# Folding the closing modulation sums of two feed-forward parts on VectorE

**Profiler page.** The page is one execution under the profiler, slowest core; times in us unless marked ns, Lnnn a source line. Parts: engine busy times, 40 slices in busy tenths (PEclk is TensorE's granted clock), DMA queues, the critical chain, the costliest instruction groups (busy, mean ns, idle before and its releaser), DMA issues.

```text
span 3029.2 us, 38342 instructions
## 1 busy us (share of the span) xinstructions
PE 2828.1 (93%) x14064; PEld 2236.0 (74%) x14064; DVE 2201.4 (73%) x2255; ACT 1273.3 (42%) x1447; POOL 181.2 (6%) x327
## 2 busy tenths in 40 slices
PE   1699999998889989999999998999889999999998
PEld 1577888876765868888888886444768888888886
DVE  7599989886882868888888885299756655555565
ACT  2356744336983454333333334201345333333333
POOL 0012211132231000000000000000000000000000
PEclk8799999999999999999999998999999999999998
DMA  9777787667654959888898983544256666656663
GB/s 399 286 252 274 280 301 255 203 208 222 207 166 170 376 197 356 334 302 339 326 344 334 347 334 117 167 152 153 70 179 251 203 201 206 208 202 214 207 205 114
DMA packets 322176, 731.65 MB, mean 242 GB/s; under 512 B 48128, under 2 KB 64336, under 8 KB 293648
## 3 DMA queue, kind: packets, MB, share of 16 engines
q1 hardware_dynamic: 316256, 709.85, 66.4%
q0 software_dynamic: 5808, 20.35, 1.9%
HBM read 710.45 MB, written 19.69 MB: 241 GB/s over the span
## 4 chain that ended last, share of the span: by engine, by line
PE 81%; DVE 9%; ACT 4%; DMA 3%; issue 2%; DVEq 0%; SPq 0%; ACTq 0%
PE psg L733 44%; PE psg L739 22%; PE psg L720 7%; DMA aring<-in_ada_w 2%; DVE wlo L1181 2%; PE pst L710 1%; PE psn L1034 1%; DVE cv L1424 1%; PE psn L1144 1%; DVE y L1725 1%; ACT rv L2109 1%; DVE aacc L1299 1%; PE psn L760 1%; DMA wraw<-d_rr 0%; PE psn L710 0%
## 5 line engine op out<-in xcount | busy, mean ns | idle before, releaser
L1849 ACT ACTIVATE whi<-wraw 128x2048 fp32r<-128x2048 f32 x400 | 766.4, 1916 | 1180.7 <-PE psg L739 1057.1
L1181 DVE TENSOR_TENSOR wlo<-wraw,whi 128x2048 fp32r<-128x2048 f32 x400 | 916.6, 2292 | 456.0 <-ACT whi L1849 455.4
L733 PE MATMUL psg<-whi,h_hi 128*128 128x512 f32 x2304 | 725.2, 396 | 23.1 <-DVE h_lo L1805 13.2
L733 PE MATMUL psg<-whi,h_lo 128*128 128x512 f32 x2304 | 714.6, 391 | 0.0
L739 PE MATMUL psg<-wlo,h_hi 128*128 128x512 f32 x2304 | 572.3, 391 | 7.9 <-DVE wlo L1181 7.9
L733 PEld LDWEIGHTS psg<-whi,h_hi 128*128 128x128 f32 x2304 | 431.4, 189 | 115.3 <-issue 25.7
L739 PEld LDWEIGHTS psg<-wlo,h_hi 128*128 128x128 f32 x2304 | 433.8, 188 | 99.4 <-DVE wlo L1181 9.3
L733 PEld LDWEIGHTS psg<-whi,h_lo 128*128 128x128 f32 x2304 | 436.0, 189 | 92.3
L1191 DVE SCALAR_TENSOR_TENSOR aacc<-aring,cond,aacc 128x2048 f32<-128x2048 f32 x150 | 351.9, 2346 | 6.2 <-DMA aring<-in_ada_w 5.8
L720 PE MATMUL psg<-wraw,aring 128*128 128x512 f32 x512 | 221.1, 592 | 0.0
L733 PE MATMUL psg<-whi,g_hi 128*128 128x512 f32 x704 | 219.5, 393 | 0.0
(11 more groups left out here) (316 smaller groups left out, 2336.8 us busy)
## 6 DMA issues: line engine op xcount, KB each, us to landing
aring<-in_ada_w SPq DMA_DIRECT2D x192, 1024.0 KB, 7.4
wraw<-in_ffn_in_w SPq DMA_DIRECT2D x176, 1024.0 KB, 6.9
wraw<-in_gdn_in_w SPq DMA_DIRECT2D x96, 1024.0 KB, 5.3
wraw<-in_ffn_out_w SPq DMA_DIRECT2D x88, 1024.0 KB, 5.2
wraw<-in_cf_pw_w SPq DMA_DIRECT2D x48, 1024.0 KB, 5.3
wraw<-in_gdn_out_w SPq DMA_DIRECT2D x32, 1024.0 KB, 8.7
rr_even<-d_rr SPq DMA_DIRECT2D x8, 1024.0 KB, 6.6
wraw<-d_rr SPq DMA_DIRECT2D x8, 1024.0 KB, 5.7
```

Source lines behind the costliest of these rows:

```text
L733: mm(ps[:, t, 0:width], a[:, kc, t * P:(t + 1) * P], wh, start=first and j + n == 0, stop=False)
L1181: tt(wlo[:, j % 2, :], wraw[:, j % 4, :], whi[:, j % 2, :].bitcast(F32), SUB).then_inc(w_lo, 1)
L1849: av(whi[:, j % 2, :], wraw[:, j % 4, :], ACT.Copy).then_inc(w_hi, 1)
```

**Starting point.**

| what | us |
| --- | --- |
| median of 3 runs (3026.4 to 3035.09) | 3030.74 |
| profiled execution, its own time | 3030.81 |
| its span | 3029.2 |
| TensorE matmul busy | 2828.1 (93%) |
| VectorE busy | 2201.4 (73%) |
| ScalarE busy | 1273.3 (42%) |
| GpSimd busy | 181.2 (6%) |
| low part of the last gated block, second part: start, duration | 2987.47, 1.22 |
| low part of a weight just before it: start, duration | 2985.26, 2.29 |
| transposition of the partials on VectorE elsewhere, median of one | 2.305 |
| their reduction elsewhere, median of one | 2.275 |
| four additions of `mod_fold` elsewhere, together | 0.71 |

**Reference program.**

```python
for i in range(DEPTH):
    mod = (cond @ ada_w[i] + ada_b[i])[:, None, :]
    sh1, sc1, g1, sh2, sc2, g2 = jnp.split(mod, 6, axis=-1)
    ...
    h = rmsnorm(x, norm_w[i, 2]) * (1 + sc2) + sh2
    gate, up = jnp.split(h @ ffn_in_w[i], 2, axis=-1)
    h = (jax.nn.silu(gate) * up) @ ffn_out_w[i]
    x = x + (1 + g2) * rmsnorm(h, norm_w[i, 3])
```

**Change tried.** At the end of both feed-forward parts the closing sum of `g2` no longer goes through `fin` and `mod_add`. VectorE transposes the partials and reduces them behind the low part of the second output weight, TensorE folds them with one matmul behind the second output tile, and `mod_fold` and `cw_col` stand behind the second `y_sum`. `g_low` of the last group comes ahead of the low part of the second output weight. The low parts of the third and fourth weight stand ahead of the first `y_sum` and right behind it.

```diff
 # TensorE
-                def outs(n, S, par, g, gpar):
+                def outs(n, S, par, g, gpar, after=None):
                     for j in range(4):
                         sl(S + j, (par + j, gpar + j), g + j, [range(4)], g_hi, g_lo,
                            ready=lambda _: (g_lo_ok, GRP * f + n + 1))
+                        if after:
+                            after(j)
...
                 turn(GRP - 1)
-                pe.wait_ge(mod_ok, 10 + f)
-                fin(176 + 16 * f, aacc3[:, 0, :])
-                outs(GRP - 1, s0 + 2 + 6 * (GRP - 1), 0, g0 + 8 + 12 * (GRP - 1), 0)
+
+                def closing(j):
+                    if j == 1:
+                        pe.wait_ge(mod_ok, 10 + f)
+                        fold_parts(14 + 2 * f)
+                outs(GRP - 1, s0 + 2 + 6 * (GRP - 1), 0, g0 + 8 + 12 * (GRP - 1), 0, closing)
...
 # VectorE
                 lo(gl, g0)
                 mul(GRP - 1, Sl - 1, gl)
+                g_low(GRP - 1)
                 lo(gl + 1, g0 + 1)
-                g_low(GRP - 1)
-                mod_add(11 + f, 5 + 6 * f)
-                cw_col(1 + 2 * f, 11 + f)
+                blocks = hf3[:, :, :, :].rearrange("p a b t -> p (a b t)")
+                turn_parts(176 + 16 * f, aacc3[:, 0, :], blocks)
+                sum_parts(blocks, 13 + 2 * f)
+                lo(gl + 2, g0 + 2)
                 for j in range(4):
                     y_sum(Sl + j, gl + j + 1, j, j, GRP - 1)
-                    if j < 2:
-                        lo(gl + j + 2, g0 + j + 2)
+                    if j == 0:
+                        lo(gl + 3, g0 + 3)
+                    if j == 1:
+                        mod_fold(11 + f, 5 + 6 * f)
+                        cw_col(1 + 2 * f, 11 + f)
                     if j == 2:
                         dve.wait_ge(cw_land, 16 * (2 * f + 2))
                         for n in range(3):
```

**Forecast.** The prediction took TensorE to bound the two feed-forward ends and VectorE to set the tail. Small TensorE gains against the wait for the column at both ends gave about 25 us of loss: 3055 us, range 3046 to 3062.

**After the run.** Run time went up by 0.86%.

The kernel became slower. After the change it takes 3059.27 us (median of 4 runs, 3056.11 to 3062.65), before it 3030.94 us in the same series. The ratio is 1.0086, with a 95% interval from 1.0074 to 1.0098: 28.3 us more. The profiled execution took 3062.65 us, with a span of 3061.0 us.

The account below looks back on a forecast made before the run.

Parts of the forecast that it names:

- The path: Both feed-forward ends: closing matmuls leave TensorE's path, but VectorE's scaling waits for the column, ahead of the last y addition.
- The size: Last y addition 11 to 14 us later at the second end, 13 to 15 at the first; about 25 us in sum.
- the second addition ended: Second feed-forward end: in the new order the second y addition ends near 3004.4 to 3007.2 us.
- the column took: Second end, behind the second y addition: the fold and the column add 1.0 us, before 0.5 us for the issue.
- from the write's issue to the read's: Second end: the column's trip to DRAM and back takes 10.15 us from issue to issue.
- the read landed: Second end: the column's read lands 7.5 us after its issue in the median, at 3023.6 to 3026.4 us.
- the pace of the matmuls: Matmuls behind the one-column ones could run at full pace, winning another 1.4 us (first end) and 2.9 us (second).
- The earlier start of TensorE: After the last gated block TensorE resumes perhaps 1.4 us earlier at the first end and 3 us at the second.
- the way to a gain that the prediction named: Both ends: column's trip covered, scaling does not wait, earlier start and most pace kept: 3024 us; faster by over 0.3%: 0.03.

**Why the prediction was right.**

The main cause of the loss of 28.3 us is that the scaling column now starts its trip through DRAM behind the second output tile instead of ahead of the first, and VectorE waits for it, 15.2 us at each of the two ends. Moving the column alone in the old kernel, with nothing of the fold, took 3059.34 us, as the whole change took 3059.27; keeping the whole change but computing the column early (of another, ready modulation vector) took 3032.22 us, beside 3032.81 us for the kernel before on that chip.

An end is here the time from the start of VectorE's last gated product to the start of the last addition to `y`, and all parts of the two ends come from one profiled execution of each kernel.

- **The path.** The prediction was that the closing matmuls leave TensorE's path, but that VectorE's wait for the column sets both ends, since the scaling that needs it stands ahead of the last addition to `y`. The trace has just this: at the second end the fourth output tile is complete at 3032.75 us and its addition starts at 3047.67 us.
- **The size.** The second end was forecast to lose 11 to 14 us and lost 12.45; the first 13 to 15 us and lost 14.41. The loss was put at about 25 us, though these two ranges add up to 24 to 29 us, and is 26.9 us at the ends. The terms behind it held less exactly, and partly cancel, which is luck: at the second end the second addition ended 24.3 us behind the start of the gated product, forecast 21.2 to 24.0; from there the column took 0.7 us for four additions and 0.2 us for itself, forecast 1.0 together; from the write's issue to the read's it took 9.94 us, forecast 10.15; and the read landed after 6.2 us, forecast 7.5.
- **What was left open and did not come: the pace of the matmuls.** The prediction held it possible that the sixteen matmuls behind the pause would run at full pace once the one-column matmuls were gone, worth 1.4 and 2.9 us. They did not. From start to start of the next group they took 6.59 us at the second end (3007.46 to 3014.05), against 6.48 before, and 5.35 at the first, against 5.18. The clock that they had is in the rows below.
- **The earlier start of TensorE came, and is small.** TensorE starts the first output tile 4.84 us behind the start of the gated product at both ends, instead of 5.90 and 7.79 us: 1.1 and 2.9 us earlier, forecast 1.4 and 3. With the column taken off the path, 0.7 and 2.4 us of it arrive at the last addition.
- **What the prediction did not name.** Part of the column's lateness comes from the low part of the fourth weight, which now stands ahead of the second addition and holds it back by 4.25 us at the second end. Whether the forecast counted this, its text doesn't say. Where only the column was moved, this low part stands ahead of the column too, so no run tells what the change would cost without it.
- **What the prediction did not have.** 2.3 us between the two ends, in a stretch that the change doesn't touch: from the last addition of the first end to the last gated product of the second. It is 1121.8 us after the change, 1121.8 us in the change with the column early and 1121.7 us in the change with the fold one output tile earlier, but 1119.8 us where the column alone was moved and 1119.55 us before. These 2.3 us take back most of the 3.1 us that the ends win once the column's trip is covered, so the way to a gain that the prediction named, 3024 us with a covered trip, would not have come either: the pace that it counts on did not come, and the kernel with the early column was 0.6 us under the kernel before, which the interval of the ratio (0.9989 to 1.0008) doesn't tell from nothing.

The Trainium skill, "DMA: Bandwidth & Descriptors", section "Anatomy of one DMA — SWDGE (gpsimd) path", gives a DMA issued by GpSimd a fixed cost of about 2.0 us plus its bytes at 436 GB/s. By that the write of 8 KB would be about 2.0 us and the read of 1 MB about 4.4 us, an estimate worked out from that page, and the trip of 16.2 us would have been over nearly 10 us earlier. At the two ends the traces here have 9.5 to 11.8 us from the write's issue to the read's and 5.5 to 8.7 us for the read, so the measurement decides; the write scatters each partition's 16 values over DRAM, 128 values apart, and no run here varied that.

For the pace, the stretches of TensorE's work at the second end of the kernel before (the one-column matmuls, then the sixteen behind them; length, busy time of the five engines, granted clock, DMA share, GB/s):

```profile
2985.46:2991.04 5.58, 5.58 (x35) 5.58 (x33) 3.22 (x2) 1.02 (x1) 0.00 (x0) 0.61 0.01 3
2991.04:2997.30 6.26, 6.26 (x17) 4.91 (x18) 0.35 (x2) 0.00 (x0) 1.16 (x1) 0.53 0.15 1
```

and the answering stretches of after (from the gated product to the first output tile, then the sixteen matmuls and the first two low ones):

```profile
3002.62:3007.46 4.84, 1.09 (x9) 0.89 (x9) 2.60 (x3) 2.94 (x2) 0.00 (x0) 0.93 0.00 0
3007.46:3014.30 6.84, 6.84 (x18) 5.35 (x19) 6.56 (x3) 0.00 (x0) 0.00 (x0) 0.55 0.00 0
```

In the sixteen matmuls the granted clock falls to 0.53 and 0.55, close to the lower of its two levels, 1.2 of 2.4 GHz, in both. Before, TensorE was busy by its records all through the 5.58 us of one-column matmuls, and the clock was at 0.61 in them already. After, it worked 1.09 us, on eight transposes, in 4.84 us, and the clock fell just behind. At the first end it was 0.71 in the sixteen matmuls before (1840.19 to 1845.37 us) and 0.68 after (1841.82 to 1847.17 us). So the one-column matmuls did not keep the clock up there, and taking them away did not bring it back.

**What to carry to other kernels.**

Taking work off the engine that bounds a stretch helps only if its result is not needed soon: before a sum is moved later, follow what hangs on it to the end, here two DMAs of 16 us together, and compare the place where its last consumer waits. In the kernel before the trip was over only 0.9 and 3.2 us ahead of that consumer, and the column was moved by about 17 us. A wait in an engine's order also holds up the instructions behind it that don't need what it waits for; the last addition to `y` lost over 12 us to a column that it does not read.

**What was not expected of the hardware.**

The stretch between the two feed-forward ends is 2.3 us longer after the change. These 2.3 us lie in two groups of matmuls behind pauses of TensorE in the convolution part. The first is 24 records of matmuls against ones, which started behind the same wait of 1.99 us in both kernels. The stretch of it before, then after (length, busy time of the five engines, granted clock, DMA share, GB/s):

```profile
2113.35:2120.06 6.71, 6.71 (x24) 5.71 (x25) 6.58 (x18) 3.21 (x2) 0.00 (x0) 0.78 0.43 175
```

```profile
2130.43:2138.62 8.19, 8.19 (x25) 6.74 (x26) 8.06 (x21) 3.22 (x2) 0.00 (x0) 0.64 0.35 144
```

The same work took 1.5 us more, at a granted clock of 0.64 instead of 0.78, in a part of the program whose code is the same. The same records took 8.2 us with the whole change and the column early and 8.1 us with the fold one output tile earlier, at 0.64 and 0.65, and 6.8 us where the column alone was moved, at 0.77. The other 0.7 us come at the first weight tile behind the layer norm, whose sixteen matmuls start 1.46 us late and end 2.18 us late: 5.80 us at a granted clock of 0.62 instead of 5.08 us at 0.71. Up to there the two traces agree to 0.03 us from the last addition of the first end on. Length times granted clock is the same before and after, 5.2 us in the first group and 3.6 us in the second, so by these numbers the clock accounts for the difference. Why it is lower there in the kernels with the fold isn't shown, and each kernel has one profile.

The read of the column, 1 MB, landed in 5.5 us in one place and in 8.7 us in the same place started 9.5 us earlier (counted from the gated product), when other loads ran beside it and the DMA engines were 0.96 busy. An estimate of such a trip from a median has this much play.
